# Sample attention in a new order, with trunk steps one place later and two fetch queues shared out, in a hybrid decoder step on one core

**Profiler page.** The page is one execution under the profiler, slowest core; times in us unless marked ns, Lnnn a source line. Parts: engine busy times, 40 slices in busy tenths (PEclk is TensorE's granted clock), DMA queues, the critical chain, the costliest instruction groups (busy, mean ns, idle before and its releaser), DMA issues. The chain is left out here.

```text
span 1961.3 us, 23490 instructions
## 1 busy us (share of the span) xinstructions
PE 1763.8 (90%) x8251; PEld 1302.3 (66%) x8283; DVE 1060.8 (54%) x2107; ACT 638.1 (33%) x1154; POOL 126.4 (6%) x218
## 2 busy tenths in 40 slices
PE   6699999999999989995788886799999988879998
PEld 1487877877787768771667773444555547877886
DVE  0377657854795469534368575555555527213323
ACT  3325434334443333223052551233334331111100
POOL 3111110000000000000130000000000002000000
PEclk9699999999999999998799556899999995559999
DMA  7437665444644374445462101000000004105341
GB/s 262 165 128 252 194 215 220 152 160 150 239 147 165 132 226 161 153 145 164 97 174 69 33 15 51 19 25 20 25 6 27 1 1 132 62 16 176 130 136 55
DMA packets 145122, 230.55 MB, mean 118 GB/s; under 512 B 14518, under 2 KB 98135, under 8 KB 144534
## 3 DMA queue, kind: packets, MB, share of 16 engines
q1 hardware_dynamic: 117507, 162.03, 26.0%
q0 software_dynamic: 15920, 53.55, 7.4%
q10 hardware_dynamic: 11579, 13.48, 2.3%
HBM read 175.27 MB, written 56.15 MB: 118 GB/s over the span
## 5 line engine op out<-in xcount | busy, mean ns | idle before, releaser
L655 PE MATMUL ps<-h_hi,w_hi 128*128 128x512 f32 x832 | 342.0, 411 | 2.6 <-DMA w_lo<-split_weights 2.6
L657 PE MATMUL ps<-h_lo,w_hi 128*128 128x512 f32 x832 | 326.5, 392 | 0.0
L656 PE MATMUL ps<-h_hi,w_lo 128*128 128x512 f32 x832 | 326.2, 392 | 0.0
L2249 PE MATMUL ps<-pT,values 128*65 128x512 f32 x412 | 215.0, 605 | 1.2 <-issue 0.2
L2311 ACT ACTIVATE pT<-ps 128x512 f32<-128x512 f32 x206 | 123.1, 597 | 274.5 <-PE ps L2236 174.7
L2391 DVE TENSOR_REDUCE part_max<-ps 128x1 f32<-128x512 f32 (+3 forms) x272 | 142.6, 557 | 108.2 <-PE ps L2264 47.2
L1035 DVE SCALAR_TENSOR_TENSOR c_acc<-c_u,par,c_acc 128x512 f32<-128x512 f32 x240 | 180.2, 751 | 6.8
L655 PEld LDWEIGHTS ps<-h_hi,w_hi 128*128 128x128 f32 x832 | 157.8, 190 | 39.2 <-issue 9.3
L656 PEld LDWEIGHTS ps<-h_hi,w_lo 128*128 128x128 f32 x832 | 157.6, 189 | 36.5 <-issue 6.3
L657 PEld LDWEIGHTS ps<-h_lo,w_hi 128*128 128x128 f32 x832 | 157.3, 189 | 34.0
L2842 PE MATMUL ps<-w_out_hi,y_hi 128*128 128x512 f32 (+1 forms) x272 | 107.8, 396 | 10.2 <-DVE w_out_lo L2862 10.1
(11 more groups left out here) (613 smaller groups left out, 3041.8 us busy)
## 6 DMA issues: line engine op xcount, KB each, us to landing
w_hi<-split_weights SPq DMA_DIRECT2D x78, 512.0 KB, 3.7
w_lo<-split_weights SPq DMA_DIRECT2D x78, 512.0 KB, 4.6
w_raw<-in_w_in SPq DMA_DIRECT2D x26, 512.0 KB, 4.6
split_weights<-w_hi POOLq DMA_DIRECT2D x26, 512.0 KB, 5.5
split_weights<-w_lo POOLq DMA_DIRECT2D x26, 512.0 KB, 6.5
x_in<-in_x_prompt SPq DMA_DIRECT2D x4, 2048.0 KB, 9.6
tm<-in_x_prompt SPq DMA_DIRECT2D x16, 512.0 KB, 4.4
out_y_prompt<-y_out SPq DMA_DIRECT2D x16, 512.0 KB, 2.9
```

The costliest lines, as they stand in the source:

```text
L655: m.matmul(out, w_hi[:, b, kk, :], hh[:, kk, :], start=(kk == 0), stop=False)
L656: m.matmul(out, w_lo[:, b, kk, :], hh[:, kk, :], start=False, stop=False)
L657: return m.matmul(out, w_hi[:, b, kk, :], hl[:, kk, :], start=False, stop=(kk == KT - 1))
L2249: m.matmul(k.ps[0:VW, 5 + b, :], k.va[:, t, b, :], pT[:, i % NPT].rearrange("p h q -> p (h q)"), start=first, stop=end).then_inc(z["pv_don ...
```

**Old kernel.**

- median of three runs: 1962.84 us (1959.87 to 1964.89)
- the profiled execution: 1962.87 us
- its span, first to last instruction: 1961.3 us
- mean granted TensorE clock: 0.899
- TensorE matmul busy: 1763.8 us, 90% of the span
- VectorE / ScalarE / GpSimd busy: 1060.8 / 638.1 / 126.4 us
- trunk: about 160 to 933.9 us
- sample attention: 1617.5 to 1758.5 us

**Reference program.**

```python
def nsa_core(q, qpos, kc, vc, ks, vs, kw, vw, kpos, gates):
    s_c = einsum('nqhd,ncd->nqhc', q, kc) * scale           # 127 compressed blocks
    p_c = masked_softmax(s_c, cvalid)
    o_c = einsum('nqhc,ncd->nqhd', p_c, vc)
    score = where(forced, inf, where(valid, block_importance(p_c.sum(axis=2), ns), -inf))
    _, idx = top_k(score, 16)                                # 16 blocks of 64 rows
    s_s = einsum('nqhd,nqkd->nqhk', q, ks[idx]) * scale      # selected rows
    o_s = einsum('nqhk,nqkd->nqhd', masked_softmax(s_s, smask), vs[idx])
    s_w = einsum('nqhd,nkd->nqhk', q, kw) * scale            # window of 512 rows
    o_w = einsum('nqhk,nkd->nqhd', masked_softmax(s_w, wmask), vw)
    return gates[..., 0:1]*o_c + gates[..., 1:2]*o_s + gates[..., 2:3]*o_w
```

**Modification.** Trunk: the steps of slots 29 to 33 move one slot back, to 30 to 34 (`LATE_SLOTS = 5`), and the load table counts them in five slots. Of the last four groups of pages, GpSimd fetches one half, behind its stores; `late_in` are its semaphores.

Sample attention, by part:
- `keys` handles eight pages: eight ordinary fp32 products with the identity instead of transposes. Even pages go to PSUM partitions 0 to 63, odd ones to 64 to 127. `scores` multiplies two stacked pages at once with a query tile `q2` that is block-diagonal (8 moving columns, the other page's rows zero). 12 batches instead of 24.
- The mask leaves the operands. VectorE builds it as `mask` [8, 2, 512], two products spread it over partition halves, and VectorE adds it at the end. The key loop no longer waits for the block choice: batches 0 to 3 start among the opening steps.
- Order: selected pages of samples 0 and 1, windows, selected pages of samples 2 and 3. The window softmax and values come first, and VectorE's 16 pairs (`dots`) are split around them.
- Values alternate between an even and an odd sample in the two partition halves; `combine` brings the odd half back (`o_odd`). Subtraction is one instruction.
- Window loads have a semaphore each and are issued between ScalarE's copies; SP and POOL fetch 32 late pages each.

```diff
-    put(29, "qA", 0), put(29, "cB")
-    put(30, "cR"), put(30, "qR", 0), put(30, "bA")
...
+    put(30, "qA", 0), put(30, "cB")
+    put(31, "cR"), put(31, "qR", 0), put(31, "bA")
...
             def next_page(u):
                 sp.wait_ge(z["page_tr"], u - NPB + 1)
-                for half in range(2):
+                for half in range(2 if u < 2 * NPB else 1):
                     fetch_page(k, sp, page, first_in[u % NPB], u, half)
...
+            pool.wait_ge(table_in, 16)
+            for u in range(2 * NPB, 3 * NPB):
+                pool.wait_ge(z["page_tr"], u - NPB + 1)
+                fetch_page(k, pool, page, late_in[u % NPB], u, 1)
...
+                        pe.wait_ge(first_in[t % NB], 64 * 2 + 32)
+                        pe.wait_ge(late_in[t % NB], 32)
...
+        batches = ([("sel", n, b8) for n in (0, 1) for b8 in range(2)] + [("win", n, 0) for n in range(0, NS, 2)]
+                   + [("sel", n, b8) for n in (2, 3) for b8 in range(2)])
...
+            keys_out(0)
+            keys_out(1)
+            load_win(2)
+            act.wait_ge(z["ex"], 1)
...
+            for e in range(2, NE):
+                keys_out(e)
+                for n in {2: (3,), 3: (4, 5), 4: (6,), 5: (7,)}.get(e, ()):
+                    load_win(n)
+                if e == NE - 2:
+                    act.wait_ge(z["sub"], 1)
...
+            def keys(e):
...
+                for j, (n, g) in enumerate(pages_of(e)):
+                    src = (pages(k, n) if kind == "sel" else win[:, n])[:, g:g + 2, 0:HD]
+                    for odd in range(2):
+                        last = m.matmul(k.ps[odd * HD:(odd + 1) * HD, 3 + e % 2, j * P:(j + 1) * P], src[:, odd, :], k.ident[:, :],
+                                        start=True, stop=True)
...
+            def scores(e):
...
+                    last = m.matmul(bank[:, at:at + 2 * H], kT[:, e % 4, j * P:(j + 1) * P],
+                                    q2[:, n, :, :].rearrange("p a h -> p (a h)"), start=True, stop=True)
...
+                for n in range(0, NS, 2):
+                    for g in range(G):
+                        for odd in range(2):
+                            out = k.ps[odd * HD:(odd + 1) * HD, 7, (n + odd) * H:(n + odd + 1) * H]
+                            last = m.matmul(out, v(n + odd, g), p4[:, n + odd, g, :], start=(g == 0), stop=(g == G - 1))
...
+            for e in range(4, NE):
+                keys(e)
+                scores(e - 1)
+                if e == WIN_DONE + 1:
+                    pe.wait_ge(z["osum"], 1)
+                    pool_max(0)
+                elif e == WIN_DONE + 2:
+                    spread_max(0)
+            scores(NE - 1)
...
+            pe.wait_ge(z["mask_in"], 1)
+            for j in range(2):
+                last = m.matmul(B_ps[j * HD:(j + 1) * HD, :], one[0:NS, 0:HD], mask[:, j].rearrange("a n g h -> a (n g h)"), start=True, stop=True)
...
+            dots(2, 8)
+            dve.wait_ge(z["scd"], WIN_DONE)
+            first_max(0, w4)
+            dots(8, 9)
+            row_max(0)
+            dots(9, 11)
+            subtract(0, 1, GW, w4)
+            dots(11, 16)
+            combine(0, 1)
...
+            v.tensor_copy(prob[:, 0:c], B_ps[:, 0:c]).then_inc(z["added"], 1)
             dve.wait_ge(z["added"], 1)
...
+            v.tensor_tensor(prob[:, 0:c], S_ps[:, 0:c], prob[:, 0:c], ALU.add)
+            v.tensor_tensor(prob[:, c:2 * c], B_ps[:, c:2 * c], part[:, :, :, :].rearrange("p n g h -> p (n g h)"), ALU.add).then_inc(z["added"], 1)
```

More of the change, by code:

```diff
@@ L283, in split_name @@
     return u.rstrip("0123456789"), int(u[-1])
+LATE_SLOTS = 5
 def trunk_order():
-    near = {p: [] for p in range(NU + 4)}
+    near = {p: [] for p in range(NU + LATE_SLOTS)}
     def put(p, *step):
@@ L2465, in wait_pages @@
             else:
[L2466 to L2487, removed]
+                for landed in late_in[n]:
+                    eng.wait_ge(landed, 16 * PAGES // 2)
         def fetch(eng, parity):
-            for n, g in ((n, g) for n in LATE[0::2] + LATE[1::2] for g in shares[parity]):
-                load_page(k, eng, n, g, late_in[n][parity])
+            for n in LATE[0::2] + LATE[1::2]:
+                for g in range(parity, PAGES, 2):
+                    load_page(k, eng, n, g, late_in[n][parity])
         @block.sync
@@ new lines, in scores @@
+            def scores(e):
+                pe.wait_ge(z["kcp"], e + 1)
+                if e == 0:
+                    pe.wait_ge(z["q_two"], 1)
+                kind = batches[e][0]
+                bank, per = (S_ps, PAGES) if kind == "sel" else (W_ps, GW)
+                for j, (n, g) in enumerate(pages_of(e)):
+                    at = (n * per + g) * H
+                    last = m.matmul(bank[:, at:at + 2 * H], kT[:, e % 4, j * P:(j + 1) * P],
+                                    q2[:, n, :, :].rearrange("p a h -> p (a h)"), start=True, stop=True)
+                last.then_inc(z["scd"], 1)
@@ L2525, in _ @@
             m.matmul(k.ps[0:HD, 7, 0:96], one[0:NS, 0:HD], gd[:, :, :].rearrange("a n g -> a (n g)"), start=True, stop=True).then_inc(z["tr0"], 1)
+            pe.wait_ge(z["q_in"], 1)
+            for n in range(NS):
+                last = m.matmul(k.ps[0:M, 5, n * H:(n + 1) * H], k.kcT[0:HD, 1 + n, 0:M], qT[:, n, :], start=True, stop=True)
+            last.then_inc(z["cs_"], 1)
             for half in range(2):
@@ L2544, in _ @@
             m.transpose(k.ps[0:M, 6, 0:Q], pc[:, 0:M], k.ident[0:Q, 0:Q]).then_inc(z["pp"], 1)
+            keys(3)
+            scores(2)
             pe.wait_ge(z["pcc"], 1)
@@ L2590, in scores @@
-            def scores(e):
-                pe.wait_ge(z["kcp"], e + 1)
-                kind, n, b4 = batches[e]
-                sel = kind == "sel"
-                rows = HD + NBLK if sel else HD
-                at = 4 * (4 * n + b4) if sel else 4 * n
-                for t in range(4):
-                    last = m.matmul((S_ps if sel else W_ps)[:, (at + t) * H:(at + t + 1) * H],
-                                    kT[0:rows, at_of(e) + t * P:at_of(e) + (t + 1) * P], qT[0:rows, n, :], start=True, stop=True)
-                last.then_inc(z["scd"], 1)
```

286 lines of the change are left out of this document (149 added, 137 removed).

**Forecast.** Bounds: TensorE in the trunk, SP's queue at its end, TensorE's instruction count and opening chain in sample attention. Sum: 1962.9 − 7.8 − 3.4 − 10.7 − 45.0 = 1896.0 us; range 1886 to 1913.

**Outcome.** Change in run time: -3.5%.

The changed kernel takes 1892.4 us (median of four runs, 1890.8 to 1896.8) where the one before took 1962.8 (1959.9 to 1964.9): ratio 0.9646, 95% interval 0.9625 to 0.9666. Forecast were 1896.0 and a range of 1886 to 1913. The profiled execution has a span of 1890.1 us, 71.2 less than before.

What follows compares the result with a forecast made beforehand.

Steps and rivals of the forecast that it cites:

- Trunk boundaries: Trunk group boundaries: moving `qA` and `cB` later removes waits of 7.8 us and half-clock column sums of 3.4.
- Trunk end: Trunk's end: SP drops 8 of 20 page transfers at 1.335 each, gain 10.7 us; POOL done near 920.
- Sample stage: Sample attention: new opening, loop and end finish at 1713.5 us instead of 1758.5, gain 45.0.
- The two halves: Sample attention: two partition halves run as two streams, `keys` in 1.7 us and 256 values in 13.8.
- rival A: Sample attention: weight loads of the two halves do not overlap, values stay at 27.3 us, total 1911; chance 0.13.
- D: Sample attention: no overlap at all, `keys` 3.4 us, batches 5.5, values 27.3, total 1932; chance 0.04.
- Change of form: Sample attention loop: changing between the array's forms costs 0.4 us per round trip.
- rival E: Sample attention: each step between halves drains the array, 0.2 us, 51 on top of no overlap, total 1983; chance 0.02.
- Rival B: Sample attention loop: clock rises to 2.4 GHz, VectorE then is the bound, total 1891; chance 0.08.

Runs made afterwards that it cites:

- experiment 1: Kernel before with the new trunk order alone (`qA` and `cB` one place later, `LATE_SLOTS` 5): 1946.1 us, ratio 0.9917.
- experiment 8: Changed kernel with SyncE's gate transfer ahead of its last page group at the trunk's end: 1892.8 us, ratio 0.9648.
- experiment 2: Kernel before with the new share of page fetches alone, GpSimd fetching one half of pages 8 to 11: 1951.7 us, ratio 0.9941.
- Experiment 4: Changed kernel with all value products of both branches in one half of the array's columns: 1911.5 us, ratio 0.9730.
- experiment 5: Changed kernel with value products in both halves, but all pages of an even sample first, then of the odd one: 1906.8 us, ratio 0.9717.
- experiment 10: Changed kernel with each batch's key products in blocks, four even pages first, then four odd: 1886.1 us, ratio 0.9600.
- experiment 11: Changed kernel with early second softmax, mask product after batch 9, window values in three parts, gates first, six GpSimd fetches, keys in blocks: 1881.5 us, ratio 0.9593.

**Why the prediction was right, point by point.**

**Trunk boundaries, 7.8 and 3.4.** The wait went, all 7.8. No new wait appeared, and one that the prediction had not looked at, 2.6 for stored weights, went with it. The clock gave about 5 rather than 3.4. Term 11.2, measured 15.0 (experiment 1), give or take the 1.5 by which the trunk differs without an edit.

**Trunk end, 10.7.** The step that failed: GpSimd was counted as done when its last fetch is issued ("done near 920"). It is 5.0 us more until the stage closes behind it, and an earlier gate transfer changes nothing (experiment 8). Of these 5.0, 3.50 are GpSimd's DRAIN, a term that the prediction did not have, and 1.2 the barrier. In experiment 2, whose trunk starts 0.6 later than that of the kernel before, the last fetch ends at 921.54 and the barrier at 926.48. By the forecast the barrier is at 933.9 - 10.7 + 0.6 = 923.8, so it comes 2.7 late, which is 10.7 less 8.0. What the DRAIN waits for is open. It takes 2.84 us in the three kernels whose GpSimd issues only stores there, and 3.45 to 3.61 where it has fetches; the fetches land 2.4 us after issue in the median, some 2 us before the DRAIN ends.

**Sample stage, 45.0.** Measured 46.7 between barriers; from its start to its last instruction 94.7 us, where the working has 96.0. Compressed values done 25.2 us into the stage (25.5 forecast); batch pitch 3.71 (3.8); VectorE's waits 3.40 and 1.26 (3.6, 1.3); VectorE later than TensorE by 2.7 (2.4); addition 1.25 (1.3); from the second maximum to the first product 4.8 (4.4), as the maximum, now read from SBUF, takes 1.05 us instead of 0.69; 256 values in 14.0 (13.8). The errors are a few tenths each, and mostly to the slow side.

**The two halves.** Everything above rests on 1.7 us for `keys` and 13.8 for the values, taken from twelve products of `ssd_c`. In the changed kernel two keys start together every 0.213 us (1622.04, 1622.25, 1622.47) and two values every 0.107. `ssd_c` moves 128 columns and the values four, so it could not exclude rival A, as the prediction says. Rival A (loads of the two halves in series) and D fall with it, and experiments 4 and 5 show that it is the alternation which does it. Experiment 4 prices rival A at 14.4 us of stage, against 15 in the prediction. "TensorE: Matmul & The Clock Gate" of the Trainium skill, section "The mechanism", under which A would hold, lets a weight load overlap running products only in another row group; here both halves share all 128 rows, and two values start per 0.107 us where one half has one, so the measurement decides against it.

**Change of form.** From the last key to the first score and back the array shows gaps; by the pitch they are 3.71 - 16 x 0.213 = 0.30 us for the round trip at 1.2 GHz, where the prediction took 0.4. The Trainium skill, "TensorEngine Tiling (Array Packing)", section "Key Properties", has the engine drain when the tiling mode changes, and the gaps agree with that. But the 0.4 was the difference between two kinds of batches, and against the pace of 12 x 0.213 = 2.56 the window batches (2.80) lost 0.24 while the page batches (2.40) lost nothing, though they too went from 64 to 128 columns and back, with transposes as keys. Which of the differences, of rows, of columns or of transposes, makes the gap was not tried. Between halves there is no such gap, so rival E falls: at 1.2 GHz alternating every product is the fastest order of those tried.

**Rival B,** a clock of 2.4 GHz in the loop, did not come in the changed kernel (0.50 throughout), but in experiments 10 and 11, and then VectorE was the bound, as B had it. In experiment 10 TensorE waited 9.62 us for it.

**The sum.** Forecast 66.9 less; measured 22.9 + 46.7 = 69.6 in the edited stages of the profiled executions, 3.4 more in the prompt's attention, and 1.8 back ahead of the trunk, both of which belong to no edit. The terms are off by +3.8, -2.7 and +1.7. That the first two lie on opposite sides is luck: with the full 10.7 at the trunk's end the kernel would have taken some 1889.7, 6.3 from the forecast instead of 3.6, though still in the range.

**A reading.** Rows 1 show half clock (5) in slices 34 to 36, not 33 to 36, and also in slices 23 and 24, where the prediction has full clock. Nothing in the sum rests on it.

**What to carry to other kernels.**

Where small products with 64 output rows are bound by loading their weights, lay the outputs in both partition halves and alternate: at 1.2 GHz it halved the time of the values (27.5 to 14.0 us), blocks gave most of it back, and going to products with 128 columns and back cost 0.30 us here. Look at the granted clock too: the order with the slower blocks won where it got the higher clock. Where two engines share a stage, read how late each is at the place where they meet: waits ahead of it are worth only that difference. And when a queue is split between engines, follow each to the barrier, past its last issue and through its DRAIN.

**What the runs showed of the hardware.**

- Of two products in different column halves the later one in program order can start first: in experiment 5 a `late_pages` product started at 1679.06, and three `early_pages` products that stand before it started at 1679.16, 1679.26 and 1679.37.
- The two streams, by which TensorE does twice as much per microsecond in `keys`, ran at 1.2 GHz for all of the loop in eight kernels, though TensorE was busy without a hole (34 of 34 us in the changed one); with the same products in blocks, 2.4 GHz was granted for 31 and 34 us (experiments 10 and 11). So the order of products that is fastest at a given clock is not the one that gets the higher clock: 3.71 us per batch against 2.50 (experiment 11, 1615.77 to 1618.27).
- Where one half's block met the other's, the gain was 0.40 us at 1.2 GHz, some four products, for blocks of 8 and of 32 products alike (experiment 5).
- GpSimd's DRAIN at the end of the trunk took 3.45 to 3.61 us in the eleven kernels in which it issued fetches up to then, and 2.84 in the three in which its last issue was a store. SyncE's took 0.01 to 0.20. With eight fetches the stage closed 4.95 to 5.06 us behind the last one, in nine kernels.
- The maximum over a view of 128x512 took 1.05 to 1.06 us read from SBUF, in all eleven kernels with the new sample stage, and 0.69 read from PSUM in the three with the old one, with the same order of elements.
